# A two-layer hybrid decoder trunk: the first gate chunks multiply the unnormalised residual

### Which function is being tuned?

```python
def rms_norm(x, g):
    y = x * lax.rsqrt(jnp.mean(x * x, axis=-1, keepdims=True) + RMS_EPS)
    return y * g

def hybrid_layer(h, ...):                       # D = 2048, branch width 1024
    xn = rms_norm(h, norm_g)
    proj = jnp.einsum("bsd,dc->bsc", xn, w_in)   # 15360 columns
    a_in, a_b, a_c, a_z, b_in, b_z, c_val, c_gate, c_z, gates = jnp.split(proj, ...)
    y_a = a_b * causal_dwconv(a_c * a_in, conv_a_w) * silu(a_z)
    y_b = ...                                    # trailing means, grouped linear map
    v = c_val * sigmoid(c_gate)                  # 8 chunks of 128 columns each
    v = causal_dwconv(v, conv_c_w) + conv_c_b    # 31 taps
    y_c = silu(layer_norm(v, ...)) * silu(c_z)
    merged = sum over branches of sigmoid(gates_b) * (y_b @ w_branch_out[b])
    h = h + merged @ w_o
    h = h + sigmoid(h @ w_ple_gate) * (p_i @ w_ple_proj)   # the embedding stage
    return h
# two layers, then a final rms_norm
```

### What was edited?

In both layers the four first `c_gate` chunks (two ring slots, both loaded first) multiply h times the norm weight in bf16, kept in `acc`, which is free at that time. The factor of the token is applied as the groups leave PSUM, ahead of the sigmoid.

In the first layer (`first_gates`) x is loaded in three token tiles of four DMAs, from two queues, and the weight loads aren't held. Per tile: squares, scaled copies, the matmuls of gate chunks 0 and 1 and of the sum of squares, then chunk 2, then the gates' exit and that tile's xn. Chunk 3 follows after the last tile.

In the second layer (`next_gates`) the embedding stage of the first layer has written the scaled copy and added up the squares, in f32 for 14 chunks; the sum is split in two bf16 parts, and with the squares of the last two chunks four matmul steps for each token tile give the statistics. xn is written while the gate chunks run.

```diff
-            hold = r_h[11] if state.setdefault("n_main", 0) < 2 else []
...
+        def sq_add(k, R):
+            ssum, r_ss = TF(4)
+            if k == 0:
+                ACT(ssum[:, R.lo:TL], h[:, k, R.lo:TL], AF.Square, r_h[k], r_ss)
+                return
+            sq, r_sq = TF(5)
+            ACT(sq[:, R.lo:TL], h[:, k, R.lo:TL], AF.Square, r_h[k], r_sq)
+            TT(ssum[:, R.lo:TL], ssum[:, R.lo:TL], sq[:, R.lo:TL], ALU.add, r_ss + r_sq, r_ss)
...
+        def first_gates(l, slots):
...
+            for t, (lo, hi) in enumerate(XT):
+                base = 3 * (t % 2)
+                sb = 6 + t % 2
+                for i4 in range(4):
+                    q = (t * 4 + i4) % 6
+                    ACT(sqv[:, q, :, :], h[:, 4 * i4:4 * i4 + 4, lo:hi], AF.Square, ...)
+                    for k in range(4 * i4, 4 * i4 + 4):
+                        TS(acc[:, k, lo:hi], h[:, k, lo:hi], norm_col(l, k), None, ALU.mult, None, ...)
+                        for c in range(2):
+                            gate_mm(c, t, k, base + c)
+                        MM(psa[:, sb, 0:362], ones[:, :], sqv[:, q, k % 4, :], (k == 0), (k == 15), ...)
+                ACT(rs[:, lo:hi], psa[:, sb, 0:362], AF.Ln, ...)
+                ACT(rs[:, lo:hi], rs[:, lo:hi], AF.Exp, ...)
+                for k in range(16):
+                    gate_mm(2, t, k, base + 2)
+                for c in range(2):
+                    gate_out(c, t, base + c)
+                if t < 2:
+                    xn_tile(t)
+                gate_out(2, t, base + 2)
+            for t in range(3):
+                for k in range(16):
+                    gate_mm(3, t, k, 3 + t)
+            xn_tile(2)
+            for t in range(3):
+                gate_out(3, t, 3 + t)
...
+        def next_gates(l, slots):
...
+            g = [mm_group(proj_steps(slots[0], 0, acc, r_acc), R)]
+            stat(0)
+            stat(1)
+            log(0)
+            log(1)
+            g.append(mm_group(proj_steps(slots[0], 128, acc, r_acc), R, at={5: lambda: stat(2)}))
+            log(2)
+            ACT(rs[:, R.lo:TL], rst[:, R.lo:TL], AF.Exp, r_rst, r_rs, scale=-0.5)
+            gate_out(0, g[0])
+            norm(range(0, 4))
+            gate_out(1, g[1])
+            norm(range(4, 8))
...
-            rs, r_rs = rms_stats(R_in)
-            for k in range(16):
-                STT(xn[:, k, R_in.lo:TL], h[:, k, R_in.lo:TL], pcol(l * 16 + k), rs[:, R_in.lo:TL], ALU.mult, ALU.mult,
-                    r_h[k] + [r_par] + r_rs, [r_xn[k]])
+            gate_slots = [load_main(wl[:, 7 * E + j * 256: 7 * E + j * 256 + 256], 16) for j in range(2)]
+            (first_gates if l == 0 else next_gates)(l, gate_slots)
...
# the embedding stage, after h[:, oc] is complete
+                    if not last:
+                        ACT(acc[:, oc, LO:TL], h[:, oc, LO:TL], AF.Copy, ..., scale=norm_col(l + 1, oc))
+                        if oc < 14:
+                            sq_add(oc, R_out)
+                            if oc == 13:
+                                state["sq_steps"] = sq_split(R_out)
+                        else:
+                            sq, r_sq = TB(4, oc - 14)
+                            ACT(sq[:, LO:TL], h[:, oc, LO:TL], AF.Square, r_h[oc], r_sq)
+                            state["sq_steps"].append((sq, r_sq))
```

More of the change, by code:

```diff
@@ L173, in build_program @@
     S = Sched(nc)
-    dma_names = ["x0", "x1", "x2", "x3", "par", "p", "hw0", "hw1", "hw2", "hw3", "hw4", "hw5", "hr0", "hr1", "hr2", "hr3", "hr4", "hr5", "ring0", "ring1", "side0", "side1", "out0", "out1", "out2", "out3"]
+    dma_names = ["x0", "x1", "x2", "x3", "x4", "x5", "x6", "x7", "x8", "x9", "x10", "x11", "icnt", "par", "p", "hw0", "hw1", "hw2", "hw3", "hw4", "hw5", "hr0", "hr1", "hr2", "hr3", "hr4", "hr5", "ring0", "ring1", "side0", "side1", "out0", "out1", "out2", "out3"]
     def ACT(out, in_, func, reads, writes, **kw):
@@ L227, in build_program @@
         r_par = Res("par")
+        r_icnt = Res("icnt")
         r_ones = Res("ones")
@@ L282, in load_main @@
             state["ring"] ^= 1
-            hold = r_h[11] if state.setdefault("n_main", 0) < 2 else []
-            state["n_main"] += 1
-            DMA("pool", ring[:, s, 0:kch, :], src2d.rearrange("(k p) c -> p k c", p=128), hold, [r_ring[s]], f"ring{s}")
+            DMA("pool", ring[:, s, 0:kch, :], src2d.rearrange("(k p) c -> p k c", p=128), [], [r_ring[s]], f"ring{s}")
             return s
@@ L299, in load_side, with mm_group @@
             return s
-        def mm_group(steps, R):
+        def mm_group(steps, R, at=None):
             g = next_pg(R.nt)
@@ L304, in mm_group @@
             for i, (lhsT, rhs2d, shift, reads) in enumerate(steps):
+                if at is not None and i in at:
+                    at[i]()
                 for tt in range(R.nt):
@@ L311, in proj_steps @@
             return [(ring[:, slot, k, coff:coff + 128], src[:, k, :], 0, [r_ring[slot], r_src[k]]) for k in range(16)]
-        for i4 in range(4):
-            DMA("sp", h[:, 4 * i4:4 * i4 + 4, :], xT[512 * i4:512 * i4 + 512, :].rearrange("(k p) t -> p k t", p=128), [],
-                [r for k in range(4 * i4, 4 * i4 + 4) for r in r_h[k]], f"x{i4}")
+        r_x = [[Res(f"x{t}_{i4}") for i4 in range(4)] for t in range(3)]
+        XT = [(t * 362, t * 362 + 362) for t in range(3)]
         DMA("sp", par[:, :], par_d, [], [r_par], "par")
-        DMA("sp", icnt[:, :], icnt_d, [], [r_par], "par")
+        for t, (lo, hi) in enumerate(XT):
+            for i4 in range(4):
+                DMA("act" if t < 2 and i4 % 2 else "sp", h[:, 4 * i4:4 * i4 + 4, lo:hi],
+                    xT[512 * i4:512 * i4 + 512, lo:hi].rearrange("(k p) t -> p k t", p=128), [], [r_x[t][i4]], f"x{t * 4 + i4}")
+        DMA("sp", icnt[:, :], icnt_d, [], [r_icnt], "icnt")
         S.op("dve", "memset", dict(ap=ones[:, :], constant=1.0), [], [r_ones])
@@ L336, in rms_step, with sq_split @@
             rms_mm(g, k, R, sq, r_sq)
+        def sq_add(k, R):
[6 more added lines that the diff above has]
+            TT(ssum[:, R.lo:TL], ssum[:, R.lo:TL], sq[:, R.lo:TL], ALU.add, r_ss + r_sq, r_ss)
+        def sq_split(R):
+            ssum, r_ss = TF(4)
+            hi, r_hi = TB(5, 0)
+            lo, r_lo = TB(5, 1)
+            ACT(hi[:, R.lo:TL], ssum[:, R.lo:TL], AF.Copy, r_ss, r_hi)
+            TT(lo[:, R.lo:TL], ssum[:, R.lo:TL], hi[:, R.lo:TL], ALU.subtract, r_ss + r_hi, r_lo)
+            return [(hi, r_hi), (lo, r_lo)]
         def rms_finish(g, R):
@@ L348, in rms_stats, with norm_col, w, gate_mm @@
             return rms_finish(g, R)
+        def norm_col(l, k):
+            return pcol(l * 16 + k)
+        def first_gates(l, slots):
+            rs, r_rs = TF(4)
+            r_rst = [Res(f"rs{t}") for t in range(3)]
+            r_xgt = [[Res(f"xg{t}_{k}") for k in range(16)] for t in range(3)]
+            r_sgt = [[Res(f"sg{c}_{t}") for t in range(3)] for c in range(4)]
+            sqv = yb[:, :, :].rearrange("p a t -> p (a t)")[:, 0:6 * 1448].rearrange("p (b k n) -> p b k n", b=6, k=4)
+            r_sqv = [Res(f"sqv{i}") for i in range(6)]
+            def w(c, k):
+                return ring[:, slots[c // 2], k, (c % 2) * 128:(c % 2) * 128 + 128], [r_ring[slots[c // 2]]]
+            def gate_mm(c, t, k, bank):
+                lo, hi = XT[t]
+                lhsT, r_w = w(c, k)
+                MM(psa[:, bank, 0:362], lhsT, acc[:, k, lo:hi], (k == 0), (k == 15), r_w + [r_xgt[t][k], r_acc[k]], [r_bank[bank]])
+            def gate_out(c, t, bank):
+                lo, hi = XT[t]
+                sg, r_sg = TF(c)
+                TT(sg[:, lo:hi], psa[:, bank, 0:362], rs[:, lo:hi], ALU.mult, [r_bank[bank], r_rst[t]] + r_rs, [r_sgt[c][t]])
+                ACT(sg[:, lo:hi], sg[:, lo:hi], AF.Sigmoid, [r_sgt[c][t]], [r_sgt[c][t]] + (r_sg if t == 2 else []))
+            def xn_tile(t):
+                lo, hi = XT[t]
+                for k in range(16):
+                    STT(xn[:, k, lo:hi], h[:, k, lo:hi], norm_col(l, k), rs[:, lo:hi], ALU.mult, ALU.mult,
+                        [r_x[t][k // 4], r_par, r_rst[t]] + r_rs + r_h[k], [r_xn[k]] if t == 2 else [])
+            for t, (lo, hi) in enumerate(XT):
+                base = 3 * (t % 2)
+                sb = 6 + t % 2
+                for i4 in range(4):
+                    q = (t * 4 + i4) % 6
+                    ACT(sqv[:, q, :, :], h[:, 4 * i4:4 * i4 + 4, lo:hi], AF.Square,
+                        [r_x[t][i4]] + [r for k in range(4 * i4, 4 * i4 + 4) for r in r_h[k]], [r_sqv[q]])
+                    for k in range(4 * i4, 4 * i4 + 4):
+                        TS(acc[:, k, lo:hi], h[:, k, lo:hi], norm_col(l, k), None, ALU.mult, None, [r_x[t][i4], r_par] + r_h[k], [r_xgt[t][k]])
+                        for c in range(2):
+                            gate_mm(c, t, k, base + c)
+                        MM(psa[:, sb, 0:362], ones[:, :], sqv[:, q, k % 4, :], (k == 0), (k == 15),
```

(57 more changed lines are left out.)

### What did one profiled run look like?

How to read it: one execution, slowest core, us unless ns; L and a number is a source line. 1 busy time by engine, 2 the same in 40 slices (tenths; PEclk the granted TensorE clock), 3 DMA queues, 4 the chain that set the end, 5 groups by cost and what they waited for, 6 DMA issues and landing times.

```text
span 2732.3 us, 33287 instructions; the slowest of 8 cores (2721.1 to 2732.3 us)
## 1 busy us (share of the span) xinstructions
PE 2620.0 (96%) x15074; PEld 1474.3 (54%) x15168; DVE 1336.4 (49%) x1107; ACT 358.0 (13%) x335; POOL 213.6 (8%) x206
## 2 busy tenths in 40 slices
PE   3999999999999999999979999999999999999994
PEld 1566666666666666666646655544554444444442
DVE  3476676555762531212255666756467434221135
ACT  1000001101101311011120000110111022101111
POOL 0000000001000000001100000000100000000110
PEclk7899999999999999999989999999999999999997
DMA  7465565455645565566555556555565556556654
GB/s 166 47 78 70 70 77 71 69 80 66 86 65 85 79 94 72 68 78 85 68 90 66 74 78 78 74 76 76 72 79 79 82 74 107 77 71 74 89 70 141
DMA packets 353198, 218.62 MB, mean 80 GB/s; under 512 B 4000, under 2 KB 346016, under 8 KB 353056
## 3 DMA queue, kind: packets, MB, share of 16 engines
q0 software_dynamic: 345760, 188.82, 53.7%
q1 hardware_dynamic: 7296, 27.67, 3.1%
HBM read 393.55 MB, written 11.72 MB: 148 GB/s over the span
## 4 chain that ended last, share of the span: by engine, by line
PE 92%; DVE 4%; DMA 3%; ACT 1%; issue 1%; SPq 0%; DVEq 0%; ACTq 0%; POOLq 0%
PE psa L134 92%; DVE xn L134 1%; DVE Tt L134 1%; DMA par_s<-par 1%; ACT Tt L134 1%; DMA ring<-w_in 1%; DMA icnt_s<-icnt 0%; DVE h L134 0%; DVE yb L134 0%; DMA outT<-Tt 0%; SPq L134 0%; DVEq L99 0%; ACT L134 0%; ACTq L131 0%; DVEq L131 0%
## 5 line engine op out<-in xcount | busy, mean ns | idle before, releaser
L134 PE MATMUL psa<-xn,ring 128*128 128x352 bf16 (+2 forms) x11459 | 1969.3, 332 | 36.0 <-DVE xn L134 24.2
L134 PEld LDWEIGHTS psa<-xn,ring 128*128 128x128 bf16 x11520 | 1119.3, 98 | 880.6 <-DVE xn L134 42.5
L134 DVE SCALAR_TENSOR_TENSOR h<-h,par_s 128x1056 f32<-128x1056 bf16 (+1 forms) x480 | 624.1, 1300 | 13.1
L134 DVE TENSOR_TENSOR Tt<-psa,Tt 128x1056 f32<-128x1056 f32 (+2 forms) x128 | 159.2, 1244 | 713.9 <-PE psa L134 713.9
L134 ACT ACTIVATE Tt<-psa 128x1056 f32<-128x1056 f32 (+2 forms) x224 | 233.5, 1042 | 1808.0 <-PE psa L134 1781.1
L134 PE MATMUL psa<-yb,ring 128*128 128x352 bf16 (+1 forms) x1902 | 342.3, 338 | 1.0
L134 POOL DMA_DIRECT2D ring<-w_in x120 | 137.4, 1145 | 1700.4 <-PE psa L134 1672.0
L134 PEld LDWEIGHTS psa<-yb,ring 128*128 128x128 bf16 x1920 | 186.5, 97 | 153.0
L134 PE MATMUL psa<-acc,ring 128*128 128x352 bf16 (+1 forms) x1269 | 226.0, 338 | 0.6
L134 PEld LDWEIGHTS psa<-acc,ring 128*128 128x128 bf16 x1280 | 124.2, 97 | 102.0 <-issue 0.3
L134 DVE TENSOR_TENSOR h<-psa,h 128x1056 f32<-128x1056 f32 (+1 forms) x32 | 39.7, 1241 | 183.9 <-PE psa L134 183.9
(11 more groups left out here) (33 smaller groups left out, 422.4 us busy)
## 6 DMA issues: line engine op xcount, KB each, us to landing
ring<-w_in POOLq DMA_DIRECT2D x120, 1024.0 KB, 10.2
ring<-w_branch_out POOLq DMA_DIRECT2D x24, 1024.0 KB, 9.2
ring<-w_o POOLq DMA_DIRECT2D x16, 1024.0 KB, 10.6
ring<-w_ple_gate POOLq DMA_DIRECT2D x16, 1024.0 KB, 10.7
h<-xT SPq DMA_DIRECT2D x4, 2172.0 KB, 22.5
outT<-Tt SPq DMA_DIRECT2D x16, 512.0 KB, 4.5
h<-xT SPq DMA_DIRECT2D x6, 543.0 KB, 4.9
h_keep<-h SPq DMA_DIRECT2D x6, 543.0 KB, 9.2
```

What stands on the lines that cost most here:

```text
L134: ins = getattr(eng, o.meth)(**o.kw)
```

### How long did it take before?

| | before |
|---|---|
| median of 3 runs | 2810.5 us (2733.41 to 2932.87) |
| profiled execution: time; span of its slowest core | 2733.91 us; 2732.3 us |
| TensorE matmul busy | 2620.0 us (96%) |
| VectorE busy | 1336.4 us (49%) |
| ScalarE busy | 358.0 us (13%) |
| chain of waits, share of TensorE | 92% |
| granted TensorE clock, mean of the slowest core | 0.981 |

### What was expected?

TensorE was taken to bound the kernel (92% of the chain of waits). The lowest run, 2733.4 us, less 29 us (second layer 28, first about 1) gave 2704 us; range 2680 to 2775 us, within 2% at 0.75.

### Did it help?

New time over old: 0.993, so faster.

The changed kernel takes 2712.6 us (2711.7 to 2713.4); its ratio to the kernel before is 0.993, 95% interval 0.992 to 0.994: some 19 us faster.

What follows compares the result with a forecast made beforehand.

Steps and rivals of the forecast that it cites:

- Second layer, 28 us gained: Second layer's start: gate chunk and sums end at 1404 us instead of about 1432.2 us, 28 us gained.
- the first chunk and the sums: Second layer's start: statistics need 12 matmuls, not 48; at 0.165 us a matmul, chunk and sums take 10 us.
- the added ScalarE and VectorE work of the embedding stage: Embedding stage: about 3.4 us extra for each output chunk, fitting under its 8 us of matmuls.
- First layer, 1 us gained: First layer's start: gain of about 1 us, between -8 and 15, against next weights there at 101.19 us before.
- TensorE's steps through the three token tiles: First layer's gate chunks: 59 us (tile 0), 69, 80, 90 (tile 2), 100 (rest).
- the third weight load: First layer's start: begun at 90 us, lands near 101 us; four earlier loads cost 10.6 us each.
- this wait: First layer's tile handovers: TensorE stalls while VectorE normalises (6.8 us) and evicts gates, about 11 us with Ln and Exp.
- The strongest way to slower: Short x rows and low clock lose 45 us in first layer, delayed embedding evictions 40 more: 2790 us; slower had 0.05.
- the forecast without this rival: First layer's start: both slots and x need at least 52 us of transfers; second slot lands near 54 us.

### Why was the prediction right or wrong?

The kernel became 0.7% faster (ratio 0.993, 0.992 to 0.994). The main cause is the start of the second layer. There TensorE used to wait for squares, statistics and a normalisation that ran at VectorE's pace; now it multiplies the scaled residual right behind the embedding stage, and the way from that stage to the end of the four gate chunks takes 30.8 us instead of 59.4, 28.6 us less. The second layer's part alone made the kernel 26 us faster (ratio 0.9905, 0.988 to 0.993). The start of the first layer gives some of this back: on the slowest core the end of that layer comes 8.1 us late, and that part alone made the kernel some 4 us slower (1.0015, 1.0004 to 1.0026).

- **Second layer, 28 us gained: right** in size and mechanism. The forecast had the first chunk and the sums done 10 us after the stage's end; the matmuls took 7.4 us for the chunk and 1.4 and 0.8 us for the sums, without a stall. The forecast also had the added ScalarE and VectorE work of the embedding stage fit under its matmuls. It did: between 130 and 1380 us TensorE waited 4.0 us for ScalarE, 4.9 us before, and the ratios of the two parts multiply to 0.992, where the whole has 0.993.
- **First layer, 1 us gained: wrong.** TensorE's steps through the three token tiles were forecast at 59, 69, 80, 90 and 100 us, and the trace has them within 2 us: tile 1 begun at 58.9 us and two of its chunks done at 70.2, tile 2 begun at 81.4 and two of its chunks done at 91.6, all four chunks done at 101.6. The step that failed is the load of the next weights, the third weight load. It was priced near 11 us, from the mean share of the DMA engines that four loads had taken (10.6 us each), and was to land near 101 us. Asked for at 92.2 us, 2.2 us later than forecast, it took 15.5 us on the slowest core and was there at 107.7 us. So the value matmuls behind it began 6.5 us later than before (101.2 us) and not 1 us sooner; two later waits for weights (1.3 us) made most of the rest of the 8.1 us. The timeline of the kernel before had the price of this load on this core: asked for at 83.5 us, there at 101.2, 17.7 us. And the price isn't one number: the eight cores of the kernel after got this load in 9.0 to 15.6 us, those of the kernel before in 9.2 to 17.5 us, and it is the core that ends last that sets the time.
- **Why there is anything to lose.** The first two gate chunks take their weights from slot 0. Going by token tiles, that slot is in use until the last tile, and the load that needs it starts at 92.2 us, against 83.5 before. VectorE sets that moment: at a handover from one tile to the next it normalises the old tile (8.2 us) before it scales the new one. At the second handover TensorE stands 8.6 us for it; at the first only 0.95 us, for TensorE had been waiting for slot 1 meanwhile. The forecast had this wait right (about 11 us with what goes with it; 11.2 from 70.2 to 81.4 us), but not that it is the term worth mending. With the next tile scaled first, slot 0 was free 17.5 us sooner: 11 us of waits, 1 us because slot 1 landed sooner, and some 5 us because TensorE ran less at 1.2 GHz. In two of its four executions that kernel took 2692.1 and 2695.5 us, 17 to 20 us less than the full change; in the other two, 2714.5 and 2717.7 us, a pair of cores ran at a lower clock and nothing was gained. With a third weight buffer as well it took 2693.0 and 2693.7 us, 19 us under the full change (ratio to the kernel before 0.9856, 0.983 to 0.9885).
- **The time** forecast, 2704 us, was 9 us under the measured 2712.6 us, and the gain forecast, 29 us, was half as large again as the 19 us that came. The range, 2680 to 2775 us, held the time; its upper part, drawn for the spread of the times before, was not needed.
- **The strongest way to slower** was that short rows of x stretch the transfers, that TensorE runs at the low clock behind each handover, and that late evictions delay the embedding stage, 85 us lost in all. Only the clock came true: it was 0.67 to 0.78 between 58 and 92 us. Slot 1 landed at 53.0 us, where the forecast without this rival had it near 54, and the embedding stage lost nothing.

Shown are the parts' shares, the handover and the third load's wait. Not shown is why one core gets this load in 9 us and another in 15 to 18 us. On each die of the kernel after the core that asked first had it soonest (12.0 us on core 3, 9.0 us on core 7), and on those that asked up to 2 us later it took 12.0 to 15.6 us; that the cores compete for something when all ask at once fits this, but was not tried.

### What carries over to other kernels?

Price a transfer by its own row at its own place, from issue to landing, on the core that ends last, and not by the queue's mean share. When work is cut into token tiles, ask how long each weight slot stays in use: a loop with tiles outside keeps the slots that it reads to its end and shifts the next load behind it. At a handover, issue first what the bottleneck engine waits for (here the next tile's scaling), and then what only a later stage reads.

### What did the runs show of the hardware?

- An idle stretch costs twice. After TensorE's 8.6 us without work up to 81.39 us the granted clock is the lower level (1.2 GHz): two matmuls of 362 columns take 0.81 us there, and 0.47 us later in the same tile, at 2.4 GHz.

```profile
84.09 0.81 PE L134 MATMUL psa<-acc,ring 128*128 128x362 bf16 x2
...
87.03 0.47 PE L134 MATMUL psa<-acc,ring 128*128 128x362 bf16 x2
```

- A third level: in the kernel that has the first layer's part only, with the next tile scaled ahead of the handover, two neighbouring cores got 0.81 of full speed from 66 us to past 200 us, with TensorE busy nearly all the time, and came back to 1.00 under the same load. The other six had 0.94 to 0.97 from 66 to 120 us, where each stood waiting once, and 1.00 from 120 us on. Such a pair, by the mean clocks of the cores, was in all four executions of this kernel and in two of four of the full change with the same edit, and in none of the full change itself. What picks the pair and what brings it on stays open. The Trainium skill ("TensorE: Matmul & The Clock Gate", "Seeing it yourself") names a peak-current limiter that takes a whole die to 13/16 of its clock, which would be 0.81; the level agrees, the extent does not, for here it was two cores of a die and not four.
- One and the same weight load, cast from f32 to bf16 (2.1 MB read), took 9.0 to 15.6 us on the eight cores of one execution of the kernel after (issue to landing, near 90 us), and 9.2 to 17.5 us in the kernel before (near 80 us). The Trainium skill ("DMA: Bandwidth & Descriptors", "Anatomy of one DMA — SWDGE (gpsimd) path") gives a fit of 2.0 us plus bytes over 436 GB/s, by which it would be 6.8 us, an estimate; the fastest load of this size on core 0 of either kernel took 8.3 us, and the measurement decides.
